# Down projection of a hybrid decoder layer: low parts of the weights written over the raw weights, high parts in thirteen places, a stream with two more buffers

## The diff under test

The low part of a down piece no longer has a place: it is written as float32r over the raw weights, in the stream's buffer. So the down pieces need places for high parts only, and all places of both kinds, and one more, serve for it: thirteen. The buffer of a down piece is free only when TensorE has used the piece; of the eleven down transfers the last, 74, waits on this. `EARLY_DOWN` names ten down pieces in place of six: three after group 7, three after group 8, three after group 9 and one after group 10. The stream has seven buffers from the start, an eighth from q = 20, a ninth from q = 30 and a tenth from q = 41. To make room, tiles of the mixer are laid over others (`amask` and `state` over the squares of the input, `c_tok`, `ch_tok`, `b_tok`, `z_th` over later ones). So the attention mask is fetched behind the chunk masks, after q = 7 in place of q = 4, and GpSimd clears `state` after the column sums of squares. Three signals of GpSimd's are counted on others.

```diff
-RING = 6
+RING = 7
-EARLY_DOWN = [()] * 7 + [(8, 9), (10, 11), (12,), (13,)]
+EARLY_DOWN = [()] * 7 + [(8, 9, 10), (11, 12, 13), (14, 15, 16), (17,)]
-MORE = {2 * G_BR - 4: RING, 2 * G_O: RING + 1}
+MORE = {2 * G_C + RING + 1: RING + 2, 2 * G_BR - 2: RING, 2 * G_O + 3: RING + 1}
-PLACES = 6
-PLACE = [p % 2 for p in range(P_LATE)] + [n % 4 for n in range(P_DN - P_LATE)] + [(n + 2) % PLACES for n in range(KF)]
+PLACE = [p % 2 for p in range(P_LATE)] + [n % 4 for n in range(P_DN - P_LATE)]
+DOWN_PLACES = 13
...
+        down_h = w_h + w_l + [w_h4, w_l4, w_h5, w_l5, w_x5]
...
-        def piece_raw(p, hf):
+        def piece_raw(p, hf, buffers=ring):
...
+            return buffers[BUFFER[q]][:, o:o + KT * P // 2]
+        def high_of(p, hf):
+            t = w_h[PLACE[p]] if p < P_DN else down_h[(p - P_DN) % DOWN_PLACES]
+            return t[:, piece_half(hf)]
+        def low_of(p, hf):
+            return w_l[PLACE[p]][:, piece_half(hf)] if p < P_DN else piece_raw(p, hf, ring_r)
         def place_free(eng, p, hf):
...
+            if p >= P_DN + DOWN_PLACES:
+                eng.wait_ge(sig["w_used"], 2 * (p - DOWN_PLACES) + hf + 1)
             elif p >= P_DN:
                 eng.wait_ge(sig["r32_ok"], 2)
...
+                elif q in MORE and BUFFER[q] == RING + 2:
+                    complete(sp, A_FV + H - 1)
...
+                elif old // 2 >= G_DN:
+                    sp.wait_ge(sig["w_used"], 2 * (P_DN + 2 * (old - 2 * G_DN)) + 4)
...
-                if q == 4:
+                if q == 7:
                     sp.dma_start(amask[:, :], amask_d).then_inc(sig["mask_in"], 16)
...
-                dve.tensor_tensor(w_l[place(p)][:, c], piece_raw(p, 0), w_h[place(p)][:, c].bitcast(F32), ALU.subtract)\
+                dve.tensor_tensor(low_of(p, 0), piece_raw(p, 0), high_of(p, 0).bitcast(F32), ALU.subtract)\
...
+            pool.wait_ge(sig["rstat_mm"], 1)
             pool.memset(state[:, :, :], 0.0).then_inc(sig["z_ok0"], 1)
```

More of the change, by code:

```diff
@@ L143 @@
     "warm_ok": "zeros to warm up on", "v_chain": "VectorE's own: links of chains of small steps",
-    "xsq_pool": "squares by GpSimd", "xsq_act": "squares by ScalarE",
-    "xsum_pool": "first half's squares added", "xsum_ok": "all squares added to two tiles",
+    "xsq_pool": "GpSimd: squares, twice, the first half's added, high part of the narrow weights", "xsq_act": "squares by ScalarE",
+    "xsum_ok": "all squares added to two tiles",
     "rstat_mm": "column sums of squares", "diag_ok": "diagonal tiles of 1 / rms", "rown_mm": "row of 1 / rms", "xgh_ok": "high part of a block of input x gain", "xgl_ok": "its low part",
-    "xw_ok": "split input x gain, last chunk", "wsh_ok": "high part of the narrow weights", "ws2_ok": "their low part", "nar_mm": "narrow products, channel-major",
+    "xw_ok": "split input x gain, last chunk", "ws2_ok": "their low part", "nar_mm": "narrow products, channel-major",
     "nar_ok": "their copy", "rh_ok": "half of 1 / rms of the last chunk",
@@ L173 @@
     "fqt_mm": "turned", "fqt_ok": "scaled copy",
-    "fc_ok": "forget tile of a head", "fcr_ok": "with the tiles before", "s_mm": "scores of a head", "msk_ok": "masked",
+    "fcr_ok": "forget tile of a head, then with the tiles before", "s_mm": "scores of a head", "msk_ok": "masked",
     "nmx_ok": "minus the row maximum", "exp_ok": "exp and row sum",
@@ L260, in build @@
         row_hi, row_lo = rows_r[:2], rows_r[2:]
-        ring += [ring6, ring7]
-        vb, ktok, state = (sb(n, [P, H, P]) for n in ("vb", "ktok", "state"))
+        ring += [rows_ring, xw_ring, ring9]
+        ring_r += [rows_ring_r, xw_ring_r, ring9_r]
+        vb, ktok = (sb(n, [P, H, P]) for n in ("vb", "ktok"))
         (diag, rms_row, pr0, pr1, pt, qtok, qc, yc, ytap, yth, ysg, h32) = overlay(
@@ L467, in unit @@
             def unit(a, p, gaps=None, k_wait=None, o=None):
-                h, l = w_h[place(p)], w_l[place(p)]
+                h, l = w_h[PLACE[p]], w_l[PLACE[p]]
                 for k in range(KT):
@@ L903, in _ @@
                     split_ready(pe, p, n)
-                    o, c = gb[n][:, :], piece_half(n)
-                    pe.matmul(o, hT[:, k, :], w_h[place(p)][:, c], start=k == 0, stop=False)
-                    pe.matmul(o, hT[:, k, :], w_l[place(p)][:, c], start=False, stop=k == KF - 1).then_inc(sig["w_used"], 1)
+                    o = gb[n][:, :]
+                    pe.matmul(o, hT[:, k, :], high_of(p, n), start=k == 0, stop=False)
+                    pe.matmul(o, hT[:, k, :], low_of(p, n), start=False, stop=k == KF - 1).then_inc(sig["w_used"], 1)
             for n in range(2):
@@ L920, in hi @@
                 place_free(act, p, hf)
-                act.copy(w_h[place(p)][:, piece_half(hf)], piece_raw(p, hf)).then_inc(sig["hi_ok"], 1)
+                act.copy(high_of(p, hf), piece_raw(p, hf)).then_inc(sig["hi_ok"], 1)
             act.wait_ge(sig["prm_in"], 16)
```

73 lines of the change are left out of this document (35 added, 38 removed).

## The computation

```python
def rmsnorm(x, g):
    return x * lax.rsqrt(jnp.mean(x * x, axis=-1, keepdims=True) + EPS) * g

def conv_glu_ffn(xn, w_up, conv_ffn, w_down):
    h = causal_dwconv(xn @ w_up, conv_ffn)
    gate, up = jnp.split(h, 2, axis=-1)
    return (jax.nn.silu(gate) * up) @ w_down

def reference(x, ...):
    h = x
    h = h + hybrid_mixer(rmsnorm(h, norm1_g[0]), ...)
    h = h + conv_glu_ffn(rmsnorm(h, norm2_g[0]), w_up[0], conv_ffn[0], w_down[0])
    return rmsnorm(h, norm_f)
```

## The kernel as it stood

| | us |
|---|---|
| median of 3 runs | 433.65 |
| lowest, highest | 433.35, 450.51 |
| the profiled execution | 432.84 |
| its span, first to last instruction, slowest core | 431.1 |
| spans of the eight cores | 427.3 to 431.1 |

### Profiler output for the unedited kernel

How to read it: one execution, slowest core, us unless ns; L and a number is a source line. 1 busy time by engine, 2 the same in 40 slices (tenths; PEclk the granted TensorE clock), 3 DMA queues, 4 the chain that set the end, 5 groups by cost and what they waited for, 6 DMA issues and landing times.

```text
span 431.1 us, 6225 instructions; the slowest of 8 cores (427.3 to 431.1 us)
## 1 busy us (share of the span) xinstructions
PE 397.2 (92%) x2254; PEld 317.6 (74%) x2254; DVE 288.6 (67%) x620; ACT 179.7 (42%) x368; POOL 136.9 (32%) x122
## 2 busy tenths in 40 slices
PE   4888999689999999899988799999989999999992
PEld 1566888568888877688867678844579999999540
DVE  2856999984557665947859666355845453586995
ACT  3713544323443537457665467513510000032961
POOL 2520013145734455749975478300000000000000
PEclk9599999999999999989999899999999999999998
DMA  8992523032170206564559357599999999999910
GB/s 190 324 333 88 177 100 97 0 99 97 33 261 2 98 14 226 166 194 182 198 179 302 113 189 211 179 259 336 330 314 316 294 303 292 296 287 305 296 36 24
DMA packets 13095, 83.41 MB, mean 193 GB/s; under 512 B 1542, under 2 KB 1798, under 8 KB 3594
## 3 DMA queue, kind: packets, MB, share of 16 engines
q1 hardware_dynamic: 13066, 83.02, 60.4%
HBM read 82.76 MB, written 0.26 MB: 193 GB/s over the span
## 4 chain that ended last, share of the span: by engine, by line
PE 67%; DVE 19%; POOL 5%; issue 2%; ACT 2%; DMA 2%; SPq 0%; DVEq 0%; ACTq 0%; POOLq 0%
PE acc L885 18%; PE acc L513 5%; PE acc L489 4%; DVE w_l L1293 4%; PE acc L459 4%; PE acc L490 4%; PE acc L491 4%; PE acc L461 4%; PE acc L460 4%; PE gb L905 3%; POOL w_l L1175 3%; PE gb L906 2%; DVE cy L1344 2%; DMA x_in<-xT_in 2%; PE gb L659 2%
## 5 line engine op out<-in xcount | busy, mean ns | idle before, releaser
L921 ACT CAST w_h<-ring 128x512 fp32r<-128x512 f32 x188 | 109.9, 619 | 89.1 <-PE acc L491 42.1
L1293 DVE TENSOR_TENSOR w_l<-ring,w_h 128x512 fp32r<-128x512 f32 x94 | 80.4, 859 | 36.2 <-ACT w_h L921 35.8
L1175 POOL TENSOR_TENSOR w_l<-ring,w_h 128x512 fp32r<-128x512 f32 x54 | 76.1, 1413 | 53.4 <-ACT w_h L921 53.0
L885 PE MATMUL acc<-r,ring 128*128 128x128 f32 x704 | 79.1, 275 | 0.0
L885 PEld LDWEIGHTS acc<-r,ring 128*128 128x128 f32 x704 | 78.8, 192 | 0.0
L489 PE MATMUL acc<-w_h,xw_h 128*128 128x512 f32 x96 | 44.4, 463 | 8.2 <-DVE w_l L1293 6.2
L459 PE MATMUL acc<-xg_h,w_h 128*128 128x512 f32 x112 | 46.7, 417 | 2.1 <-DVE w_l L1293 2.1
L461 PE MATMUL acc<-xg_h,w_l 128*128 128x512 f32 x112 | 43.8, 391 | 0.0
L460 PE MATMUL acc<-xg_l,w_h 128*128 128x512 f32 x112 | 43.7, 390 | 0.0
L490 PE MATMUL acc<-w_l,xw_h 128*128 128x512 f32 x96 | 38.8, 404 | 0.0
L491 PE MATMUL acc<-w_h,xw_l 128*128 128x512 f32 x96 | 38.6, 402 | 0.0
(11 more groups left out here) (289 smaller groups left out, 659.4 us busy)
## 6 DMA issues: line engine op xcount, KB each, us to landing
ring<-wstream_in SPq DMA_DIRECT2D x74, 1024.0 KB, 6.1
x_in<-xT_in SPq DMA_DIRECT2D x4, 512.0 KB, 9.7
ring<-wstream_in SPq DMA_DIRECT2D x2, 512.0 KB, 8.7
msk<-masks_in SPq DMA_DIRECT2D x1, 832.0 KB, 7.7
xres<-xres_in SPq DMA_DIRECT2D x1, 264.0 KB
gf<-gf_in SPq DMA_DIRECT2D x1, 264.0 KB
amask<-amask_in SPq DMA_DIRECT2D x1, 256.0 KB, 19.2
out<-res SPq DMA_DIRECT2D x2, 128.0 KB, 2.4
```

The costliest lines, as they stand in the source:

```text
L885: mm = pe.matmul(acc[a % 2][:, c:c + P], w[:, at_w:at_w + P], r32[:, k * ROWS:k * ROWS + P], start=k == 0, stop=k == KT - 1)
L921: act.copy(w_h[place(p)][:, piece_half(hf)], piece_raw(p, hf)).then_inc(sig["hi_ok"], 1)
L1175: pool.tensor_tensor(w_l[place(p)][:, c], piece_raw(p, 1), w_h[place(p)][:, c].bitcast(F32), ALU.subtract)\
L1293: dve.tensor_tensor(w_l[place(p)][:, c], piece_raw(p, 0), w_h[place(p)][:, c].bitcast(F32), ALU.subtract)\
```

## Measured

The kernel now needs 0.9% less time.

| | before | changed |
|---|---|---|
| median (us) | 433.55 | 429.67 |
| lowest, highest | 433.35, 450.51 | 428.11, 430.91 |
| runs | 4 | 4 |
| the profiled execution, slowest core's span | 432.84, 431.1 | 430.91, 429.1 |

The ratio is 0.991 (95% interval 0.989 to 0.993): 3.9 us less, under 1%, and clearly not nothing. The forecast was 429.8. The ratios leave out runs like the 450.51, in which the cores of one die had a lower granted clock and took longer, while the medians hold them.

The account below looks back on a forecast made before the run. From 399.35 us to the end of the products, VectorE's chain of subtractions sets the time. 4.82 - 0.99 = 3.83, less 0.32 is 3.51 us; from 433.3 that gives 429.8, range 427.3 to 433.9 (the forecast's own 428.8 to 430.8, chance 0.68).

Parts of the forecast that it names:

- Eight subtractions fewer, 4.82 us: Behind group 10, VectorE makes 26 low-part subtractions, not 34, at 0.602 us each: 4.82 us off its chain.
- Lateness 0.33, 0.66, 0.99 us: Six subtractions behind each of groups 7 to 9 need 3.61 us where 3.28 are free; VectorE 0.99 late by group 10.
- In place, no extra cost: VectorE's 44 down-projection subtractions, writing over their input, still take 0.602 us from start to start.
- Rivals 2 and 3: In-place subtractions slower: rival 2, 0.69 us apart, no gain, 433.3, chance 0.07; rival 3, 0.75 apart, 436.1, chance 0.05.
- Places: Thirteen places for high parts let ACT cast down pieces 0 to 12 without waiting for TensorE; no wait added.
- The stream, 0 us: Ten buffers put transfers two tiles ahead; the last, 74, lands before ACT needs it; nothing waits, no gain elsewhere: 0 us.
- Rival 4: At the end, transfer 74 lands late, at 418.2 us, as its buffer is kept longer: 435.2 us, chance 0.04.
- The memset, 0.32 us: Near 27.4 us, GpSimd's clear of `state` holds the port against VectorE's 1 / rms chain: 0.32 us lost, bounds 0 and 0.52.
- A step of about 0.5: Sign in the changed profile: a VectorE step of about 0.5 us near 27.4 us.
- TensorE without gaps until about piece 18, last matmul about 21.6 us behind the first: Sign in the down projection: VectorE sets the end only from about piece 18; the tail is 21.6 us, 25.5 before.
- Rival 1: No lateness charged and the memset blocks nothing: gain 4.8 us, TensorE's floor of 4.9 reached too, 428.5 us, chance 0.10.
- Another stretch by over 1 us: Sign against the prediction: a stretch other than the last 36 us gains or loses over 1 us.

Follow-up runs that it names:

- early_six: The changed kernel with the old list of six early down pieces, not ten; 433.95 us, ratio to the kernel before 1.001.
- early_none: The changed kernel with no down piece split before group 10's hidden blocks; 439.68 and 441.24 us, ratio to the kernel before 1.015.
- six_places: The changed kernel with six places for high parts of the down projection, not thirteen; 433.66 us, ratio 0.9995.
- eight_buffers: The changed kernel with the stream of the kernel before, eight buffers instead of ten; 431.03 us, ratio 0.992.
- early_group6: The changed kernel with early pieces two after groups 6 and 7, three after 8 and 9, one after 10, and the clear behind the diagonal tile; 427.77 us.
- group6_eight: early_group6 with the stream of the kernel before, eight buffers; 432.32 us, ratio 0.998.

## Afterwards

### Why the prediction was right, point by point

- *Eight subtractions fewer, 4.82 us.* Shown: 26 subtractions 0.602 apart; early_six and early_none lie on the same line, one with 34, one with 44.
- *Lateness 0.33, 0.66, 0.99 us.* Measured 0.33, 0.64, 0.96. The subtraction of free time (3.28 us) from need (3.61) was right to 0.03. Net 3.83 predicted, 25.49 - 21.62 = 3.87 measured.
- *In place, no extra cost.* Shown by early_six (tail 25.48, 0.602 apart, with a duration of 0.69 for 0.68). Rivals 2 and 3, which needed 0.69 and 0.75 from start to start, fall. The row of 1.21 for 1024 columns in place was the right neighbour; the taps' 0.749 belongs to another operation.
- *Places.* Shown by six_places in kind: ACT's wait comes back and takes the whole gain. Its size I had mis-worked for that experiment, 3.0 for 3.83.
- *The stream, 0 us.* Right in the time (eight_buffers), and transfer 74 was issued 2.1 behind the first matmul, for 1.9 worked out. Rival 4 falls: no transfer of the end keeps ACT waiting. What the prediction didn't see is that with eight buffers ACT would wait 2.5 us, under VectorE's cover.
- *The memset, 0.32 us.* This is the term that was mis-sized: 0.21 measured. The step was held until the memset ended, as I said. But I counted from the step's start to the memset's end, and the step's own 0.17 us have to come off: that leaves 0.15. The memset started 0.03 behind the first step, not with it, and took 0.53 for 0.52, which makes 0.19; the rest is rounding. "A step of about 0.5" in the list of signs was 0.38. The net becomes 3.87 - 0.21 = 3.66 for 3.51, 0.15 us better than predicted.
- *TensorE without gaps until about piece 18, last matmul about 21.6 us behind the first.* Piece 18, and 21.6. Rival 1 falls, as the lateness is there in full; TensorE's floor is reached by early_group6 only.
- *Another stretch by over 1 us.* Not settled by one profile of each. From the diagonal tile to the first matmul of the down projection, the cores of the kernel before took 362.6 to 366.9 us, those of the changed one 364.2 to 367.0. The two overlap. From the start of the span to the chain's first step they took 24.9 to 27.5 us before and 24.0 to 27.5 in the changed kernel, which overlap too. The ratio stands for 3.9 us, with an interval of 3.1 to 4.8 us, and tail and memset give 3.66, so the times show no gain or loss of another stretch.
- *The forecast of 429.8 for a measured 429.67.* That it came so close is luck in part: single runs of the changed kernel lie from 428.11 to 430.91, and the 0.15 us by which the net was put too low is less than these runs can tell. What the traces confirm is the sum of its terms, 3.66 us.

### What to carry to other kernels

When work is pulled forward from a tail that an in-order engine bounds, count two things apart: what it takes from the tail, and by how much it overfills each earlier slot (free time of the slot against the work put in it). The overfill adds up over the slots and is charged to the tail, so pieces spread thinner cost less of it: nine ahead of group 10 in three slots made VectorE 0.96 us late, ten in four slots 0.63. A buffer or a place has no worth of its own: it is worth the wait that it removes in the schedule at hand, and two buffers were worth nothing with one list of early pieces and about 4 us with the next. And a gain under 1% is read best as a distance between two events on one core. In every kernel but group6_eight the tail repeated within 0.06 us from core to core, while the spans of the changed kernel's cores spread by 6.

### What the runs showed of the hardware that was not expected

- Where two memsets of GpSimd's followed each other, a waiting one-source step of VectorE's got its turn between them on five of eight cores (0.38 us for 0.17 alone) and was held across both on three (0.84 us). So several GpSimd instructions in a row may hold one such step for longer than one of them lasts, while steps of two inputs pass at 0.16 us. What decides it is open.
- Cores of one program differ by steps in the middle stretch. In the kernel before, the changed one, early_six, eight_buffers and group6_eight, the stretch from the diagonal tile to the down projection comes in four heaps, near 362.7, 364.2, 365.7 and 366.9 us, with a few cores between. In the changed kernel the four at 364.2 to 364.3 (cores 2, 5, 6, 7) have mean granted clocks of 0.977 to 0.981, the two at 366.9 and 367.0 (cores 0 and 4) 0.974 and 0.975. That the clock makes the steps is not shown, and the mean clock alone does not sort them: in the kernel before, cores 2 and 4 have 0.980 both and took 365.7 and 362.7 us. Which core is slowest, and so the time, is decided there as much as by an edit of this size.
